# Expert sums gathered by block and by token, added up in column groups of TensorE

## The edit

U rows are gathered as before, by pick. V rows are gathered by token: one indirect DMA brings the 128 rows that one token picked, one pick to a partition. For that the expert numbers and the finished weights of a block are turned on TensorE. The V rows of one token are then summed by a matmul whose weights are a window of 32 columns with that token's weight column in it and zeros in the others; tokens are dealt to the four column groups in turn. A block's V rows thus wait for all of its U rows. Seventeen buffers (nine for block 0) are used in turn by all gathers, in the order of `ORDER`. Block 0's 16 U steps stand at the jobs of w_out, its 16 V steps from w_mq to w_mo. The loops after the router are unrolled.

```diff
+WIN = 96
+ORDER = [("u", 0), ("v", 0), ("u", 1), ("v", 1), ("u", 2), ("v", 2), ("u", SMP), ("v", SMP), ("u", 3), ("v", 3)]
+def plan_gathers():
+    out, uses, last, count = {}, [0] * 17, [None] * 17, {"u": 0, "v": 0}
...
+            slot = i % (9 if b == 0 else 17)
...
-        PLACES = ([(("mix", i), n) for i, n in enumerate((0, 1, 0, 1, 0, 1, 1, 0))] + [(("turned keys", 0), 1)]
...
-                  + [(("router", x), int(x in (1, 4, 7, 9, 11))) for x in range(NSUB)])
+        U_PLACES = [("mix", i // 2) for i in range(16)]
+        V_PLACES = ([("mq", i) for i in (3, 5, 7)] + [("cross", b) for b in (2, 3, 4)] + [("mk", b) for b in (1, 3, 5, 7)]
+                    + [("mv", b) for b in (1, 3, 5, 7)] + [("mo", 2), ("mo", 5)])
...
+        def window(n, i, j):
+            o = WIN * j + 30 + 32 * i - 2 * n
+            return WX[n % 2][:, o:o + 32]
+        def token_of(m):
+            return 32 * (m % 4) + m // 4
+        def row_landed(eng, kind, b, k):
+            slot, use = GATHERS[kind, b, k][0:2]
+            eng.wait_ge(slot_in[slot], 16 * (use + 1))
+            return ROWSLOT[slot]
...
 # GpSimd
+            for kind, b in ORDER:
+                if (kind, b) == ("u", 1):
+                    pool.wait_ge(s["rqp_ready"], 2 * NSUB)
...
+                    elif kind == "u":
+                        if k % TOPK == 0:
+                            pool.wait_ge(s["picked"], PH * PICKS.index(b) + k // TOPK + 1)
+                        gather(ROWSLOT[slot], peer_u, IDX[:, b, k:k + 1]).then_inc(slot_in[slot], 16)
+                    else:
+                        n = token_of(k)
+                        gather(ROWSLOT[slot], peer_v, IDXT[b % 2][:, n:n + 1]).then_inc(slot_in[slot], 16)
...
 # ScalarE
+            def weight_gelu(b):
+                act.wait_ge(s["u_used"], used_through("u", b))
+                act.activation(DOTS, DOTS, ACT.Gelu).then_inc(s["gelu_done"], 1)
+            def spread(b, n):
...
+                act.copy(WX[n % 2].rearrange("p (j c) -> p j c", j=4)[:, :, 30:64:33],
+                         WTS.rearrange("p (j c) -> p j c", j=4)[:, :, 2 * n:2 * n + 2]).then_inc(s["wx_ready"], 1)
...
 # VectorE, after the router
+            for h in range(PH):
+                if h == 1:
+                    add_expert_rows(0)
+                if h + 1 < PH:
+                    select_head(1, h + 1)
...
+                dot_products(1, TOPK * h, TOPK * h + TOPK)
+            gates(1)
+            row_weights(1)
+            for h in range(PH):
+                select_head(2, h)
...
+            dot_products(3, NSEL // 2, NSEL)
+            gates(3)
+            row_weights(3)
+            add_expert_rows(3)
+            final_norm(6, (3,))
...
 # TensorE
-                with pe.Fori(0, NCH) as c:
-                    for k in range(CHUNK):
...
-                            last = pe.matmul(PS[:, bank + i, :], DIAG[k], VSLOT[k][:, 512 * i:512 * i + 512], start=False,
-                                             stop=False, skip_group_check=True)
...
+            def expert_rows(b, n):
+                pe.wait_ge(s["wx_ready"], (NSEL // CHUNK) * b + n + 1)
+                for i in range(2):
+                    for j in range(4):
+                        row = row_landed(pe, "v", b, CHUNK * n + 4 * i + j)
+                        for half in range(2):
+                            last = pe.matmul(PS[32 * j:32 * j + 32, 6 + half, :], window(n, i, j), row[:, 512 * half:512 * half + 512],
+                                             start=(n == 0 and i == 0), stop=(n == NSEL // CHUNK - 1 and i == 1))
+                        last.then_inc(s["v_used"], 1)
```

More of the change, by code:

```diff
@@ L133, in shape_constants, with used_through @@
     return c
+WIN = 96
+ORDER = [("u", 0), ("v", 0), ("u", 1), ("v", 1), ("u", 2), ("v", 2), ("u", SMP), ("v", SMP), ("u", 3), ("v", 3)]
+def plan_gathers():
+    out, uses, last, count = {}, [0] * 17, [None] * 17, {"u": 0, "v": 0}
+    i = 0
+    for kind, b in ORDER:
+        if (kind, b) == ("u", 1):
+            i = 0
+        for k in range(DB if b == SMP else P):
+            slot = i % (9 if b == 0 else 17)
+            i += 1
+            out[kind, b, k] = (slot, uses[slot], last[slot])
+            uses[slot] += 1
+            count[kind] += 1
+            last[slot] = (kind, count[kind])
+    return out
+GATHERS = plan_gathers()
+PICKS = (0, 1, 2, SMP, 3)
+def used_through(kind, b):
+    return sum(DB if c == SMP else P for k, c in ORDER[0:ORDER.index((kind, b)) + 1] if k == kind)
 LAYOUT = [("const", CW), ("misc", 1104), ("dvs", 1024), ("xtm", 8 * 256), ("xt", 8 * 520), ("w", 2 * 4096), ("r1", 5120), ("r2", 7680),
@@ L364, in build @@
         JUNK = at("ring", 0, 1024)
-        TV = at("r2", 5120, NB * NSUB * TOPK).rearrange("p (b x k) -> p b x k", b=NB, x=NSUB)
-        TI = at("r2", 6400, NB * NSUB * TOPK).rearrange("p (b x k) -> p b x k", b=NB, x=NSUB)
+        TVF = [at("r2", 5120, NSUB * TOPK)] + [at("r3", NSUB * TOPK * i, NSUB * TOPK) for i in range(NB - 1)]
+        TIFB = [at("r2", 5376, NSUB * TOPK)] + [at("r3", 1024 + NSUB * TOPK * i, NSUB * TOPK) for i in range(NB - 1)]
+        TV = [x.rearrange("p (x k) -> p x k", x=NSUB) for x in TVF]
+        TI = [x.rearrange("p (x k) -> p x k", x=NSUB) for x in TIFB]
         CAND, CAND2 = at("t", 0, 256), at("t", 256, 256)
@@ L395, in mtile_arrived @@
             eng.wait_ge(mtile_in[n % 2], 16 * (n // 2 + 1))
-        PLACES = ([(("mix", i), n) for i, n in enumerate((0, 1, 0, 1, 0, 1, 1, 0))] + [(("turned keys", 0), 1)]
[L401 to L405, removed]
-                  + [(("router", x), int(x in (1, 4, 7, 9, 11))) for x in range(NSUB)])
[L407 to L413, removed]
+        U_PLACES = [("mix", i // 2) for i in range(16)]
+        V_PLACES = ([("mq", i) for i in (3, 5, 7)] + [("cross", b) for b in (2, 3, 4)] + [("mk", b) for b in (1, 3, 5, 7)]
+                    + [("mv", b) for b in (1, 3, 5, 7)] + [("mo", 2), ("mo", 5)])
+        GELU_PLACE, TURN_PLACE = ("mq", 0), ("mq", 1)
+        assert len(U_PLACES) == len(V_PLACES) == NSEL // CHUNK
         block = ctx.enter_context(nc.Block())
@@ L476, in _ @@
             sp.dma_start(G, g_final.partition_broadcast(P)).then_inc(s["gains_loaded"], 16)
-            for b in range(NB):
-                sp.wait_ge(s["final_ready"], b + 1)
+            for i, b in enumerate((0, 1, 2, SMP, 3)):
+                sp.wait_ge(s["final_ready"], i + 1)
                 if b == SMP:
@@ L507, in gather @@
                 return pool.indirect_dma_start(slot, None, table[0], bass.IndirectOffsetOnAxis(idx.bitcast(U32), 0))
[L510 to L522, removed]
-                        for k in range(CHUNK):
[L525 to L542, removed]
+            for kind, b in ORDER:
+                if (kind, b) == ("u", 1):
+                    pool.wait_ge(s["rqp_ready"], 2 * NSUB)
+                if b == SMP and kind == "u":
+                    pool.wait_ge(s["sel_ready"], 1)
+                elif b != SMP and kind == "v":
+                    pool.wait_ge(s["idxt_ready"], b + 1)
+                for k in range(DB if b == SMP else P):
+                    slot, _, before = GATHERS[kind, b, k]
+                    if before:
+                        pool.wait_ge(s["u_used"] if before[0] == "u" else s["v_used"], before[1])
+                    if b == SMP:
+                        gather(ROWSLOT[slot], peer_u if kind == "u" else peer_v, SIDX[:, k:k + 1]).then_inc(slot_in[slot], 16)
+                    elif kind == "u":
[5 more added lines that the diff above has]
+                        gather(ROWSLOT[slot], peer_v, IDXT[b % 2][:, n:n + 1]).then_inc(slot_in[slot], 16)
@@ L684, in _, with keep_weights, expert_step @@
                     xt_block(N_MIX + b, b)
-            junk = PS[:, 6:8, :].rearrange("p a c -> p (a c)")
+            junk = PS[:, 4:6, :].rearrange("p a c -> p (a c)")
             def h_rows(blocks):
                 return [(b, ROWS[b], HR[0:ROWS[b], b, :]) for b in blocks]
[L690 to L695, removed]
+            def weight_gelu(b):
+                act.wait_ge(s["u_used"], used_through("u", b))
+                act.activation(DOTS, DOTS, ACT.Gelu).then_inc(s["gelu_done"], 1)
+            def keep_weights(b):
+                act.wait_ge(s["w_turned"], b + 1)
+                link(act.copy(WTS, PS[:, 7 if b == 0 else 4, P:2 * P]))
+            def spread(b, n):
+                before = used_through("v", b) - P
+                if n >= 2 or b:
+                    act.wait_ge(s["v_used"], before + CHUNK * max(n - 1, 0))
+                act.copy(WX[n % 2].rearrange("p (j c) -> p j c", j=4)[:, :, 30:64:33],
+                         WTS.rearrange("p (j c) -> p j c", j=4)[:, :, 2 * n:2 * n + 2]).then_inc(s["wx_ready"], 1)
+            def expert_step(g, place):
+                if g and place == GELU_PLACE:
+                    weight_gelu(0)
+                if g and place == TURN_PLACE:
+                    keep_weights(0)
+                    spread(0, 0)
```

(158 more changed lines are left out.)

282 lines of the change are left out of this document (104 added, 178 removed).

## What the kernel has to compute

```python
q = (xb @ w_pq).reshape(n, 8, 2, 128)
s = jnp.einsum('nhcd,hckd->nhck', q, sub_keys)
top_s, top_i = lax.top_k(s, 16)
cand_s = (top_s[:, :, 0, :, None] + top_s[:, :, 1, None, :]).reshape(n, 8, 256)
cand_i = (top_i[:, :, 0, :, None] * 128 + top_i[:, :, 1, None, :]).reshape(n, 8, 256)
best_s, best_pos = lax.top_k(cand_s, 16)
idx = jnp.take_along_axis(cand_i, best_pos, axis=-1)
g = jax.nn.softmax(best_s, axis=-1)
u = peer_u[idx]
a = jax.nn.gelu(jnp.einsum('nd,nhkd->nhk', xb, u), approximate=False)
v = peer_v[idx]
y = jnp.einsum('nhk,nhkd->nd', g * a, v)
```

## Where the time went without the edit

| what | value |
| --- | --- |
| time, median of 3 runs | 2603.51 us (2590.54 to 2604.36) |
| the profiled execution | 2593.8 us, span 2592.0 us |
| busy: PE, VectorE, ScalarE, GpSimd | 1894.6, 1571.3, 378.8, 1219.6 us |
| DMA moved, mean rate | 723.91 MB, 279 GB/s |
| gathers of `peer_u` and of `peer_v` | 520 each |
| second group's first stage (w_out) begins | about 857 us |
| its router: from, to | about 1270, 1405 us |
| selection of one head on VectorE (L1162 to L1188) | from 1839.4 to 1846.5 us |

### One profiled run, no edit

How to read it: one execution, slowest core, us unless ns; L and a number is a source line. 1 busy time by engine, 2 the same in 40 slices (tenths; PEclk the granted TensorE clock), 3 DMA queues, 4 the chain that set the end, 5 groups by cost and what they waited for, 6 DMA issues and landing times.

```text
span 2592.0 us, 19722 instructions
## 1 busy us (share of the span) xinstructions
PE 1894.6 (73%) x4940; PEld 853.2 (33%) x4940; DVE 1571.3 (61%) x3289; ACT 378.8 (15%) x859; POOL 1219.6 (47%) x1180
## 2 busy tenths in 40 slices
PE   5998789666866766469588477777767776777777
PEld 3433333441355233213244132333323232333232
DVE  1572357650139667777799777777555657655563
ACT  3012400000010022100100111111111111111121
POOL 0110001112000756446753577776777776777762
PEclk8999889677788888568789688888878888887887
DMA  6473033358443878778975799999999999999994
GB/s 263 152 278 130 33 114 146 102 201 334 178 146 106 310 281 349 252 290 310 355 265 198 265 388 379 371 385 362 371 361 376 379 370 343 392 373 359 382 360 162
DMA packets 207496, 723.91 MB, mean 279 GB/s; under 512 B 20008, under 2 KB 24872, under 8 KB 197072
## 3 DMA queue, kind: packets, MB, share of 16 engines
q0 software_dynamic: 159616, 614.54, 63.4%
q1 hardware_dynamic: 39632, 99.73, 10.5%
q10 hardware_dynamic: 8192, 8.95, 1.0%
HBM read 713.11 MB, written 10.03 MB: 279 GB/s over the span
## 4 chain that ended last, share of the span: by engine, by line
PE 37%; DVE 21%; issue 15%; DMA 13%; POOL 10%; ACT 3%; POOLq 0%; DVEq 0%; another core or an unknown queue 0%; ACTq 0%; SPq 0%
PE ps L1792 13%; PE ps L1440 13%; POOL arena L507 9%; DMA arena<-in_peer_u,arena 9%; DVE arena L812 5%; DVE arena L1114 3%; DVE arena L1105 3%; DMA arena<-in_cache_diff_v,arena 2%; PE ps L1403 1%; PE ps L1610 1%; DMA arena<-in_peer_v,arena 1%; DVE arena L1128 1%; DVE arena L1123 1%; PE ps L1805 1%; DVE arena L1125 1%
## 5 line engine op out<-in xcount | busy, mean ns | idle before, releaser
L1792 PE MATMUL ps<-arena 128*128 128x512 f32 x1536 | 781.6, 672 | 311.9 <-ACT arena L782 306.5
L507 POOL DMA_INDIRECT arena<-in_peer_u,arena x520 | 572.7, 1101 | 286.0 <-issue 126.0
L1322 DVE CUSTOM_DVE_ANT_0 arena<-arena 128x1024 f32<-128x1024 f32 x384 | 470.0, 1227 | 329.9 <-DMA arena<-in_peer_u,arena 319.1
L507 POOL DMA_INDIRECT arena<-in_peer_v,arena x520 | 563.9, 1084 | 223.9 <-issue 148.4
L1792 PEld LDWEIGHTS ps<-arena 128*128 128x128 f32 x1536 | 328.4, 217 | 765.4 <-issue 411.9
L1440 PE MATMUL ps<-arena 128*128 128x512 f32 (+1 forms) x1168 | 535.0, 616 | 19.3 <-DVE arena L812 13.8
L1440 PEld LDWEIGHTS ps<-arena 128*128 128x128 f32 (+1 forms) x1168 | 205.8, 179 | 338.1 <-issue 333.7
L498 POOL DMA_INDIRECT arena<-in_cache_diff_k,arena x32 | 30.1, 941 | 426.7 <-DVE arena L875 371.7
L1114 DVE SCALAR_TENSOR_TENSOR arena<-arena 128x1024 f32<-128x1024 f32 x128 | 164.5, 1285 | 33.3 <-DMA arena<-in_peer_v,arena 22.9
L812 DVE TENSOR_TENSOR arena<-arena,ps 128x2048 f32<-128x2048 f32 (+3 forms) x78 | 118.4, 1523 | 85.6 <-PE ps L1440 34.5
L1105 DVE CUSTOM_DVE_ANT_0 arena<-arena 128x1024 f32<-128x1024 f32 x128 | 151.5, 1226 | 21.8 <-DMA arena<-in_peer_u,arena 19.9
(11 more groups left out here) (229 smaller groups left out, 1500.0 us busy)
## 6 DMA issues: line engine op xcount, KB each, us to landing
arena<-in_w_pq SPq DMA_DIRECT2D x8, 2048.0 KB, 12.2
arena<-in_w_in SPq DMA_DIRECT2D x7, 2048.0 KB, 9.8
arena<-in_peer_u,arena POOLq DMA_INDIRECT x520, 6.0
arena<-in_peer_v,arena POOLq DMA_INDIRECT x520, 6.3
arena<-in_w_out SPq DMA_DIRECT2D x4, 2048.0 KB, 8.2
arena<-in_w_mq SPq DMA_DIRECT2D x4, 2048.0 KB, 16.5
arena<-in_w_mo SPq DMA_DIRECT2D x4, 2048.0 KB, 12.9
arena<-in_cache_mem_k SPq DMA_DIRECT2D x8, 1024.0 KB, 5.0
```

What stands on the lines that cost most here:

```text
L507: return pool.indirect_dma_start(slot, None, table[0], bass.IndirectOffsetOnAxis(idx.bitcast(U32), 0))
L1322: dve.tensor_tensor_reduce(WSLOT[k], WSLOT[k], QR[:, blk, :], 1.0, 0.0, ALU.mult, ALU.add, dots[:, k:k + 1]).then_inc(s["u_used"], 1)
L1792: last = pe.matmul(PS[:, bank + i, :], DIAG[k], VSLOT[k][:, 512 * i:512 * i + 512], start=False, stop=False, skip_group_check=True)
```

## Expected

The DMA of expert rows was taken as the bound: about 1,140 us after the router, 45 us less, and 20 us less to 40 us more ahead of it, gave 2565 us, range 2490 to 2650 us.

## On the chip

Slower: a run takes 0.94% more time than it did.

The changed kernel takes 2620.03 us (median of 12 runs, 2606.28 to 2638.93), the kernel before 2597.84 us beside it. The ratio is 1.0094, 95% interval [1.0066, 1.0121]: 22 us slower, 0.9%, which is clear of the noise though small, where 2565 us and a faster kernel had been forecast. The profiled execution took 2615.96 us, its span is 2614.1 us.

The account below looks back on a forecast made before the run.

Parts of the forecast that it names:

- blocks 1 to 3 and the sample would take about 45 us less: From the router's end to the kernel's end: about 1,140 us after the change, 45 us less than the 1,187 before.
- the forecast's own terms: After the router: 784 gathers about 1,093 us, block 1's U stage losing some 40 us, the end an estimated 15 us.
- every gather was held to cost 1.39 us: Expert-row gathers: 128 rows of 4 KB, 0.524 MB, at 376 GB/s take 1.39 us each.
- The end shrank as forecast: Kernel's end: with the sample group worked in ahead of block 3, only sum, norm and store remain, an estimated 15 us.
- VectorE would set the pace of block 1's U stage: Block 1's U stage: dot products and a selection make 27 us a head against 22 us of DMA, losing some 40 us.
- a V row in column groups would cost TensorE 0.7 to 1.4 us: V sums: four matmuls a row in column groups cost 0.7 to 1.4 us, to keep up with 1.39 us a row.
- The way to the other side that was named: V sums: column groups delayed at low clock, over 1.8 us a row, add about 150 us, about 2,720 us; slower 0.25.
- U rows would stretch w_out to about 180 us: The w_out stage: block 0's U rows stretch it to about 180 us of pure DMA, some 105 us more.
- the stages up to w_mo would become shorter by about as much as w_out grew: Stages up to mo: shorter by about the some 105 us that w_out gains; block 0 loses 164.5 us of VectorE sums.
- the router would fall from 135 us towards 103: Router: falls from 135 us towards its 103 us of PE work, while the DMA idles there.
- everything ahead of block 1 would take between 20 us less and 40 us more: All stages before block 1, w_out and router included: between 20 us less and 40 us more in sum.

## Looking back

### Why the prediction was wrong

The main cause of the measured outcome is the placement of block 0's U steps. All 16 beside w_out make that stage as long as GpSimd takes to issue the gathers of 128 U rows: 210.5 us instead of 98.7, with issues and the gaps between them in 200 us of it and TensorE busy for 71. The stages from w_mq to the router give back only 58 of these 112 us, and the stages behind them 38. With the U steps spread over w_out, w_mq and cross attention, and the V steps behind them up to w_mo, the kernel took 2584.8 us, 35 less than the change as it was made and 0.9958 of the kernel before, against 1.0094. With five of block 0's V steps in the router as well it took 2549.5 us, 0.9814 of the kernel before (0.9758 to 0.9871); with these five alone moved it took 2615.3 us, no clear difference. So the placement costs about 70 us, half of it undone by spreading the U steps, and with a better one the new order is worth about 45.

Point by point:

- That blocks 1 to 3 and the sample would take about 45 us less: right in the number, in part by luck. They took 37.9 us less, counted from block 1's first gather; the forecast's own terms (1,093, 40 and 15 us) add up to 1,148 and not 1,140, hence 39 less. Both sides of that difference were some 35 us too long. For the kernel before, 35 us ahead of the first gather were counted in. For the changed kernel every gather was held to cost 1.39 us, the rate of the mixed stage at 99% busy DMA engines, but 128 V rows took 166 us, 1.30 each, at 405 GB/s, which is some 37 us over three blocks. The end shrank as forecast: the last V rows run at 399 GB/s up to 8 us before the end.
- That VectorE would set the pace of block 1's U stage, 27 us a head and so 216 in all: the stage took 223 us, but for another reason. Gather issues and the gaps between them are 94% of the chain that ended last there. With one operand of the dot products in PSUM the issues were no longer held back, and the same work of VectorE took 196 us.
- That a V row in column groups would cost TensorE 0.7 to 1.4 us, below the 1.39 us of its transfer: the conclusion right, the size too high. Eight rows took 3.69 us, 0.46 a row, at a granted clock of 1.00 (2.4 GHz). The way to the other side that was named, column groups that hold each other up at a low clock, did not happen: the V stages ran at a clock of 0.98 to 0.99.
- That U rows would stretch w_out to about 180 us, some 105 more: 210.5 us and 112 more. The forecast took transfers as the limit. With the activations in PSUM, where an issue was not held, the stage took 185 us; so 25 us of the miss are issues held back by VectorE.
- That the stages up to w_mo would become shorter by about as much as w_out grew: this is the step that failed. From w_mq to w_mo they became 27 us shorter, not 105. The step was argued from VectorE alone, and its relief came: VectorE's work there fell from 264 to 68 us, TensorE's idle time from 116 to 25 us, and TensorE's other matmuls took 209 us instead of 242, at a granted clock of 0.94 instead of 0.78. But block 0's V rows had moved to TensorE, in whose order they stand between the dense matmuls, and there they took 97 us: 16 steps of 3.7 us are 59, and the rest is mostly waiting for rows inside a step. This term the forecast put at nothing, though its own 0.7 to 1.4 us a row would have made it 90 to 180 us.
- That the router would fall from 135 us towards 103: right. Its matmuls ran from 1377 to 1486 us, 109 us; router and first selection fell from 154.8 to 123.3 us. That the DMA idles there (39 GB/s) was seen beforehand and its price not put into the sum. By itself it had none, but with the U steps spread the five V steps in the router gained 35 us.
- That everything ahead of block 1 would take between 20 us less and 40 us more: it took 60 us more.

Issues of gathers that VectorE holds back are not the cause, though lifting them is worth more than the change. With one operand of the dot products in PSUM, where they are not held, the changed kernel took 2532.6 us, and the kernel before, with this done in blocks 1 to 3 alone, 2519.4. After the router both kernels pay for them, 59 and 70 us. In w_out they are 25 of the 112 us, and come with the number of gathers that were put there: 1.30 us an issue in both kernels.

What stays open: the placements tried are a few of many, so 45 us is what the new order gained here, not its limit, and no run separates what its parts gained (V rows by token, the shared buffers, the sample ahead of block 3, the unrolled loops). Placement and PSUM operands were not tried together. Nor were more than nine buffers tried for block 0: up to the end of w_mo GpSimd waited 145 us for TensorE to free one, and no run shows what this costs.

### What to carry to other kernels

When work is moved to another engine, sum the stage that receives it and the stage that loses it by the engine that sets the pace in each afterwards, and write down what the moved work costs there: here 97 us on TensorE stood in no term. Gathers that are bound to one stage make it at least as long as their issue and their transfer, so spread them over stages whose engines they do not need, and count a stage without transfers as a loss only if work that waits elsewhere could have stood in it. Before rearranging work around a transfer limit, look whether the issue of the transfers is held by another engine: in the changed kernel's trace the U stages of blocks 1 to 3, with dot products beside the issues, ran at 308 to 383 GB/s, and their V stages at 399 to 407.

### What the runs showed of the hardware

A gather's issue on GpSimd takes 0.94 us, or up to 1.99 us while VectorE runs dot products of two SBUF operands back to back; with one operand in PSUM it took 0.94 us beside dot products of the same length (1218 against 1226 ns). The Trainium skill, "SBUF — State Buffer", section "SBUF: two separate sides", says that VectorE operations with two SBUF inputs and GpSimd operations that read SBUF exclude each other for a whole instruction. The traces agree for GpSimd, whose held issue is longer by 1.05 us where a dot product takes 1.23; that VectorE waits in its turn they do not show, since its dot products are hardly longer beside held issues (1226 against 1218 ns). The price here was 76 us of 2595 in the kernel before and 87 of 2620 in the changed one.

The gathers of 128 rows of 4 KB moved 409 GB/s when their issue was not held, against 376 GB/s in the best of the windows of the kernel before (1460 to 1870 us). So the "99% busy" DMA engines of the kernel before had not been at their limit: a busy share of 0.99 went with 376 GB/s, and 1.02 with 405 to 407. A share near 1 did not mean here that transfers alone filled the time.

Matmuls into four column groups overlap almost wholly even when four in a row go to the same group: 32 of 128x512 elements took 3.69 us, 0.115 us each, where the w_mq jobs beside them in the same trace, on the whole array at the same clock, took 14.03 us for 32, 0.44 us each. That is 3.8 to 1. The Trainium skill, "TensorE: Matmul & The Clock Gate", section "Part 3: Packing small matmuls — row/col tiling", says that matmuls at different tile positions of the array, rows or columns, run concurrently in it; the trace agrees for column groups.
